# A transformer kernel: operand halves made earlier and kept in DRAM, weight splits of the gate product moved one tile ahead, mLSTM row work spread over five slots

**Profile.** One profiled execution on the slowest core, in us unless ns is written; L12 is line 12 of the kernel. 1 busy time (PEld: TensorE's weight loads), 2 busy tenths in 40 slices (PEclk: granted clock), 3 DMA queues, 4 the chain that ended last, 5 costly groups with the idle time before them and its releaser, 6 DMA issues.

```text
span 2512.6 us, 29294 instructions
## 1 busy us (share of the span) xinstructions
PE 2458.7 (98%) x11538; PEld 1967.5 (78%) x11538; DVE 1488.9 (59%) x2466; ACT 1029.7 (41%) x1581; POOL 79.1 (3%) x115
## 2 busy tenths in 40 slices
PE   6999999999999999999999999999999999999999
PEld 4888887877867888887887788888677767888886
DVE  5886535776658333336564865634866759655337
ACT  4232234544546333333444433333645655333333
POOL 0000201000001000000100000000000000000000
PEclk8999999999999999999999999999999999999999
DMA  9555547432222333222321332224221203333231
GB/s 371 174 196 187 191 142 167 92 68 51 68 69 91 117 101 96 94 96 93 97 89 59 101 101 98 87 94 141 82 92 65 81 27 100 101 101 101 92 126 67
DMA packets 236296, 274.29 MB, mean 109 GB/s; under 512 B 8664, under 2 KB 222296, under 8 KB 235904
## 3 DMA queue, kind: packets, MB, share of 16 engines
q1 hardware_dynamic: 223296, 231.78, 29.9%
q0 software_dynamic: 11088, 37.46, 4.5%
q10 hardware_dynamic: 1776, 3.18, 0.3%
HBM read 263.98 MB, written 14.94 MB: 111 GB/s over the span
## 4 chain that ended last, share of the span: by engine, by line
PE 86%; DVE 7%; ACT 4%; issue 2%; DMA 0%; DVEq 0%; POOL 0%; ACTq 0%
PE G L2182 73%; PE X L2182 2%; PE G L2666 1%; PE X L2646 1%; PE G L2210 1%; DVE wl L1434 1%; PE G L2214 1%; PE G L2211 1%; DVE yl L1472 1%; DVE h L1540 1%; ACT yh L874 1%; PE G L2604 1%; PE X L2407 1%; PE X L2571 1%; PE X L2655 1%
## 5 line engine op out<-in xcount | busy, mean ns | idle before, releaser
L1434 DVE TENSOR_TENSOR wl<-raw,wh 128x1024 fp32r<-128x1024 f32 (+1 forms) x394 | 472.2, 1203 | 642.2 <-ACT wh L806 641.9
L806 ACT ACTIVATE wh<-raw 128x1024 fp32r<-128x1024 f32 (+1 forms) x394 | 405.9, 1036 | 747.6 <-PE G L2182 696.2
L2182 PE MATMUL G<-yh,wh 128*128 128x512 f32 x1696 | 680.1, 401 | 4.1 <-DVE yl L1452 2.1
L2182 PE MATMUL G<-yl,wh 128*128 128x512 f32 x1696 | 661.9, 390 | 0.0
L2182 PE MATMUL G<-yh,wl 128*128 128x512 f32 x1696 | 661.9, 390 | 0.0
L2182 PEld LDWEIGHTS G<-yh,wh 128*128 128x128 f32 x1696 | 319.2, 188 | 84.5 <-issue 18.8
L2182 PEld LDWEIGHTS G<-yl,wh 128*128 128x128 f32 x1696 | 319.0, 188 | 68.7
L2182 PEld LDWEIGHTS G<-yh,wl 128*128 128x128 f32 x1696 | 319.3, 188 | 64.8 <-issue 2.4
L2182 PE MATMUL G<-hidh,wh 128*128 128x512 f32 x704 | 274.0, 389 | 0.0
L2182 PE MATMUL G<-hidl,wh 128*128 128x512 f32 x704 | 273.9, 389 | 0.0
L2182 PE MATMUL G<-hidh,wl 128*128 128x512 f32 x704 | 273.9, 389 | 0.0
(11 more groups left out here) (387 smaller groups left out, 3204.5 us busy)
## 6 DMA issues: line engine op xcount, KB each, us to landing
raw<-in_ffn_w_in SPq DMA_DIRECT2D x44, 1024.0 KB, 4.9
raw<-in_ffn_w_gate SPq DMA_DIRECT2D x22, 1024.0 KB, 5.2
raw<-in_ffn_w_up SPq DMA_DIRECT2D x22, 1024.0 KB, 5.2
ada_c<-in_ada_w POOLq DMA_DIRECT2D x20, 1024.0 KB, 5.7
raw<-in_ffn_w_down SPq DMA_DIRECT2D x16, 1024.0 KB, 5.2
raw<-in_w_in SPq DMA_DIRECT2D x16, 1024.0 KB, 9.5
raw<-in_ffn_w_out SPq DMA_DIRECT2D x16, 1024.0 KB, 5.3
ada_z<-in_ada_w SPq DMA_DIRECT2D x14, 1024.0 KB, 10.9
```

Of the source, the lines that this page charges most:

```text
L806: nc.scalar.activation(place(wh), src, ACT.Copy).then_inc(hi, 1)
L1434: nc.vector.tensor_tensor(place(wl), src, f32(place(wh)), ALU.subtract).then_inc(lo, 1)
L2182: ins = nc.tensor.matmul(bank, a, b, start=first and i == 0, stop=last and i == 2)
```

**Old kernel.**

- median of 3 runs: 2514.18 us (2512.03 to 2520.39)
- the profiled execution's own time: 2514.38 us
- span in the profile: 2512.6 us
- PE (TensorE matmul) busy: 2458.7 us (98%)
- PEld (weight load) busy: 1967.5 us (78%)
- DVE (VectorE) busy: 1488.9 us (59%)
- ACT (ScalarE) busy: 1029.7 us (41%)
- POOL (GpSimd) busy: 79.1 us (3%)
- mean granted clock of TensorE: 0.992

**Reference program.**

```python
def first_block(x, ...):
    y = rmsnorm(h, ffn1_pre_g[l]) * (1.0 + sc1) + sh1
    y = swiglu(y, ffn1_w_gate[l], ffn1_w_up[l], ffn1_w_down[l])
    h = h + FFN_RESIDUAL_WEIGHT * g1 * rmsnorm(y, ffn1_post_g[l])
    y = rmsnorm(h, mix_pre_g[l]) * (1.0 + sc2) + sh2
    y = token_mix(y, ...)              # mLSTM and HGRN2 heads, then @ w_out
    h = h + g2 * rmsnorm(y, mix_post_g[l])
    ...                                # the second FFN, as the first

# mLSTM: rows of log gates for each token
    log_f = jax.nn.log_sigmoid(gates[:, MLSTM_HEADS:])
    bcum = jnp.cumsum(lf, axis=-1)
    m_t = jnp.maximum(inter, jnp.max(d, axis=-1))
    h = num / jnp.maximum(jnp.abs(den), jnp.exp(-m_t))[..., None]

def second_block(x, p, ...):
    for i in range(DEPTH_2):
        ...                            # attention, then the convolved FFN
        gate = jax.nn.sigmoid(rms_norm(x, g[4]) @ ple_w_gate[i])
        x = x + gate * (p[i] @ ple_w_proj[i])
```

**Modification.** Three edits. First, the halves of layer 1's `p` and of its projection weights are no longer made behind the mixer: `later_halves` loads three blocks of 128 x 1024 during the first FFN's down product, ScalarE and GpSimd split them, and six halves of 512 KB are stored to DRAM; `load_halves` brings them back at the end of the mixer, by GpSimd's DMA queue. Second, in the gate stage the weight split behind tile t is that of tile t + 5 of the ring in place of t + 4, and the last split behind the loop falls away. Third, the mLSTM rows are made in slots 16 to 20 in place of 17 and 18, with waits at the start of the next slot, and TensorE's row matmuls wait for the running maximum (`row_max`) and no longer for the clipped row behind it (`row_done`); ScalarE's exponential of that row moves from slot 19 to slot 21. Declarations of semaphores are left out.

```diff
@@ -99,9 +99,15 @@
         with ExitStack() as c:
             yo_att = sb("yo_att", [P, KT, S], F32, c)
+        with ExitStack() as c:
+            sb("under_later", [P, 4, S], F32, c)
+            later_h = sb("later_h", [P, D], F32R, c)
+            later_l = sb("later_l", [P, D], F32R, c)
         yh = sb("yh", [P, KT, S], F32R)
         with ExitStack() as c:
             p32 = sb("p32", [P, 2, S], F32, c)
+            sb("under_later_32", [P, 4, S], F32, c)
+            later_32 = sb("later_32", [P, D], F32, c)
         with ExitStack() as c:
...
@@ -536,7 +545,9 @@
         PHL = ((hidl[:, 4:6, :], hidl[:, 6:8, :]), (hidh[:, 8:10, :], hidh[:, 10:12, :]))
         PW = ((flat(mqk[:, 4:8, :]), flat(hidh[:, 0:4, :]), flat(hidl[:, 0:4, :])),
-              (flat(att[:, :, :]), flat(hidl[:, 10:14, :]), flat(hidl[:, 18:22, :])))
+              (None, flat(hidl[:, 10:14, :]), flat(hidl[:, 18:22, :])))
+
+        LATER = ((2, 0), (5, 0), (7, 1))
         HALVES = (slice(0, D), slice(D, 2 * D))
@@ -586,6 +597,7 @@
         skew_dram = nc.dram_tensor("rpb_skew", (16 * 16, 8, 15 * 32), F32, kind="Internal").ap()
         rpb_dram = nc.dram_tensor("rpb_rows", (16, 16, 15, 32), F32, kind="Internal").ap()
+        later_dram = nc.dram_tensor("later_halves", (3, 2, P, D), F32R, kind="Internal").ap()
         proj_dram = nc.dram_tensor("proj_rows", (2, P, KT, S), F32, kind="Internal").ap()
...
@@ -639,16 +645,11 @@
                 if n == UB["ffn0"] + 2 * J + 10:
                     sp.wait_ge(lev_ready, 1)
-                    load_p(0)
-                if n == UB["mixo"] + 2:
-                    sp.wait_ge(done, BB["mixo"])
-                    load_p(1)
+                    sp.dma_start(p32[:, :, :], A["pT"][0].rearrange("(k p) t -> p k t", p=P)).then_inc(p_in, 16)
                 if n == UB["mix"] + 1:
                     sp.wait_ge(done, BB["ffn0"] + GU + 20)
-                    load_pw(0)
-                if n == UB["ffn1"]:
-                    sp.wait_ge(nd_mm, 8)
-                    load_pw(1)
+                    sp.dma_start(PW[0][0].rearrange("p (k n) -> p k n", n=D), cols(A["ple_w_proj_2"][0], 0, D))\
+                        .then_inc(p_in, 16)
                 if n == UB["mix"] + 4:
@@ -707,19 +708,42 @@
                     pool.dma_start(dbias[:, x % 2, :], src).then_inc(dbias_in[x % 2], 16)
 
-            def p_lower(layer):
-                pool.wait_ge(ph_ready, layer + 1)
-                ph, pl = PHL[layer]
+            def lower_halves():
+                pool.wait_ge(pw_hi, 1)
+                ph, pl = PHL[0]
                 nc.gpsimd.tensor_tensor(flat(pl), flat(p32[:, :, :]), f32(flat(ph)), ALU.subtract)\
-                    .then_inc(pl_ready, 1)
-
-            def pw_lower(layer):
-                if layer:
-                    pool.wait_ge(mt_mm, NH)
-                src, upper, lower = PW[layer]
+                    .then_inc(pw_lo, 1)
+                src, upper, lower = PW[0]
                 for i, c in enumerate(HALVES):
-                    pool.wait_ge(pw_hi, 2 * layer + i + 1)
+                    pool.wait_ge(pw_hi, i + 2)
                     nc.gpsimd.tensor_tensor(lower[:, c], src[:, c], f32(upper[:, c]), ALU.subtract).then_inc(pw_lo, 1)
+
+            def load_halves():
+                pool.wait_ge(half_out, 96)
+                pool.wait_ge(nd_mm, 2 * NH)
+                for i, to in enumerate(PHL[1]):
+                    pool.dma_start(flat(to), later_dram[2, i]).then_inc(halves_in, 16)
+                pool.wait_ge(mt_mm, NH)
+                pool.wait_ge(o_ready, 2 * NH)
+                for i, to in enumerate(PW[1][1:]):
+                    for k in range(2):
+                        pool.dma_start(to[:, HALVES[k]], later_dram[k, i]).then_inc(halves_in, 16)
+
+            def later_halves():
+                pool.wait_ge(done, BB["ffn0"] + GU)
+                for r in range(3):
+                    if r < 2:
+                        pool.dma_start(later_32[:, :], A["ple_w_proj_2"][1][r * P:(r + 1) * P, :])\
+                            .then_inc(later_in, 16)
+                    else:
+                        pool.dma_start(later_32.rearrange("p (k t) -> p k t", t=S),
+                                       A["pT"][1].rearrange("(k p) t -> p k t", p=P)).then_inc(later_in, 16)
+                    pool.wait_ge(later_hi, r + 1)
+                    nc.gpsimd.tensor_tensor(later_l[:, :], later_32[:, :], f32(later_h[:, :]), ALU.subtract)\
+                        .then_inc(later_lo, 1)
+                    pool.wait_ge(later_lo, r + 1)
+                    pool.dma_start(later_dram[r, 0], later_h[:, :]).then_inc(half_out, 16)
+                    pool.dma_start(later_dram[r, 1], later_l[:, :]).then_inc(half_out, 16)
 
@@ -735,6 +759,7 @@
                                bass.AP(band.tensor, band.offset + 40 + q, [[BIAS_ROW, 16], [64, 15], [1, 32]]))\
                     .then_inc(rpb_out, 16)
+            later_halves()
 
@@ -745,16 +770,14 @@
                     pool.dma_start(rows_skew, rows_dram.rearrange("h (a s) -> h a s", a=1)
                                    .broadcast_to([8, P, BIAS_ROW])).then_inc(rows_skew_out, 16)
-                    p_lower(0)
-                    pw_lower(0)
+                    lower_halves()
                 if e == 3:
                     for n in range(NH * TT):
                         pool.wait_ge(wexp, n + 1)
                         w = C2[:, n % 2, 0:P]
                         nc.gpsimd.affine_select(out=w, in_=w, compare_op=ALU.is_ge, fill=0.0, base=0,
                                                 pattern=[[1, P]], channel_multiplier=-1).then_inc(wdiag, 1)
-                    p_lower(1)
-                    pw_lower(1)
+                    load_halves()
                 if e == 7:
@@ -805,18 +828,21 @@
                 nc.scalar.activation(place(wh), src, ACT.Copy).then_inc(hi, 1)
 
-            def p_upper(layer):
-                act.wait_ge(p_in, 16 * (layer + 1))
-                if layer:
-                    act.wait_ge(nd_mm, 2 * NH)
-                else:
-                    act.wait_ge(done, BB["ffn0"] + GU + 20)
-                nc.scalar.activation(flat(PHL[layer][0]), flat(p32[:, :, :]), ACT.Copy).then_inc(ph_ready, 1)
-
-            def pw_upper(layer, i):
-                act.wait_ge(pw_in, 16 * (layer + 1))
-                src, upper, _ = PW[layer]
+            def p_upper():
+                act.wait_ge(p_in, 32)
+                act.wait_ge(done, BB["ffn0"] + GU + 20)
+                nc.scalar.activation(flat(PHL[0][0]), flat(p32[:, :, :]), ACT.Copy).then_inc(pw_hi, 1)
+
+            def pw_upper(i):
+                act.wait_ge(p_in, 32)
+                src, upper, _ = PW[0]
                 nc.scalar.activation(upper[:, HALVES[i]], src[:, HALVES[i]], ACT.Copy).then_inc(pw_hi, 1)
+
+            def later_upper(r):
+                act.wait_ge(later_in, 16 * (r + 1))
+                if r:
+                    act.wait_ge(half_out, 32 * r)
+                nc.scalar.activation(later_h[:, :], later_32[:, :], ACT.Copy).then_inc(later_hi, 1)
 
@@ -938,16 +964,20 @@
                         q, ch = divmod(s, 3)
                         last = s == 11 and t == 1
+                        if f == 0 and (s, t) in LATER:
+                            later_upper(LATER.index((s, t)))
                         if f == 0 and s == 10:
                             if t == 0:
-                                p_upper(0)
+                                p_upper()
                             else:
-                                pw_upper(0, 0)
-                                pw_upper(0, 1)
+                                pw_upper(0)
+                                pw_upper(1)
                         if not last:
                             split_hi(b + 4)
                         if f == 0 and s == 6 and t == 0:
                             setup()
+                        if f == 0 and s == 8 and t == 0:
+                            act.wait_ge(half_out, 96)
                         if ch == 2:
@@ -958,14 +988,8 @@
                         split_hi(BB[name] + b + 4)
                     out_tile(e, b, BB[name] + b, TB[name] + b, yo)
-                    if name == "mixo" and b == 3:
-                        p_upper(1)
                     if 4 <= b < 7:
                         split_hi(BB[name] + b + 4)
-                    if name == "mixo" and b in (4, 5):
-                        if b == 4:
-                            act.wait_ge(o_ready, 2 * NH)
-                        pw_upper(1, b - 4)
                 root(e)
@@ -1146,7 +1170,7 @@
                         st.do(nc.scalar.activation(t, t, ACT.Exp, scale=-1.0))
                         nc.scalar.activation(t, t, ACT.Ln, bias=1.0).then_inc(row_l, 1)
-                    if s == 19:
+                    if s == 21:
                         act.wait_ge(row_done, 1)
@@ -1295,8 +1319,8 @@
                             turn_back(e, 0)
```

(49 more changed lines are left out.)

**Forecast.** TensorE was taken to bound the kernel, so only its idle stretches and the low clock behind them could be won. Gains of 6, 5 to 6 and 2 us were summed to 13 us, giving 2501 us, between 2495 and 2508.

**Effect.** The kernel needs nearly the same time, 0.17% more.

The changed kernel takes 2519.82 us (median, 2517.51 to 2522.8) against 2514.55 us for the kernel before, beside it: a ratio of 1.0017, 95% interval 1.0011 to 1.0024. It is 5.3 us slower, where 13 us less were forecast. The profiled executions are 3.2 us apart (spans of 2512.6 and 2515.8 us).

What follows compares the result with a forecast made beforehand.

Steps and rivals of the forecast that it cites:

- The step that failed: Under the first FFN: three added splits and 4.5 MB of traffic lie where TensorE has weights four tiles ahead.
- The rival that was named: First FFN: ScalarE waits for stores to DRAM, TensorE starves three times by some 10 us; 2524 us; chance of slower 0.03.
- The 6 us behind the mixer: Behind the mixer's output product: halves made earlier cover TensorE's 4.9 us wait; clock costs up to 1.9 us more; 6 us.
- The 2 us of the mLSTM rows: mLSTM rows: TensorE's 1.5 us wait for a head's pair, with half of that window's clock loss; 2 us.
- The 5 to 6 us of the gate stage: Layer 0's gate stage: split a tile earlier ends a wait up to 3.8 us; clock loss up to 3.7; 5 to 6 us.

Runs made afterwards that it cites:

- the cured one: The changed kernel with the eight copies to rpb_skew issued first and the second and third block of later halves split earlier: 2503.32 us, ratio 0.9952.

**Why the prediction was wrong.**

The main cause of the measured outcome: the new work was put ahead of older DMA copies in GpSimd's program, and so moved them into the busiest stretch of weight loads. Eight copies of 480 KB went from 308 to 384 us and one of 4 MB from 373 to 388 us. Beside them the weight load that TensorE came to wait for took 26.8 us in place of 13.1, TensorE stood 14.5 us in front of the norm's sums behind the first FFN, and with the low clock that followed it was 16.5 us late. This was shown from both sides. The kernel before, with only those copies held back, took 2529.2 us in place of 2514.7. And the changed kernel took 2503.3 us with the eight copies put back and two blocks of the halves split 11 and 17 us earlier, which cleared the 4 MB copy, although all the added work was still there. Putting back the times of the copies alone was not enough: with both issued as before and the blocks left in place, the last store queued behind the 4 MB copy and the kernel took 2516.9 us.

- **The step that failed** was the one that weighed the added work: three splits and 4.5 MB of traffic under the first FFN would lie where TensorE has weights four tiles ahead, and cost nothing. What was missing is the order: a function of loads, waits and stores holds everything behind it in the same engine's program, and what stood behind it was 7.8 MB of copies. That term is +16.5 us. Where the blocks were split clear of the copies, the work did cost as little as forecast (a wait of 1.1 us).
- **The rival that was named** for a slower kernel, 2524 us with ScalarE waiting for the stores to DRAM, is not what happened: those stores landed in 2.9 to 4.8 us. That its time is near the 2519.8 measured is luck, and its own terms, three times 10 us less the 13 gained, give 2531 and not 2524. Its mechanism did appear when the 4 MB copy was put in front of the last store: that store took 20.2 us and ScalarE stood 11.1 us for it.
- **The 6 us behind the mixer** were right. The accumulation's operation is back at 0.69 us, from up to 2.91 us beside GpSimd's subtractions; the wait of 4.9 us is gone and the granted clock of 765 to 812 us is 1.00 in place of 0.96, which are its two levels of 2.4 GHz and, for part of the stretch, 1.2 GHz. From the mixer's output product to the second FFN's opening TensorE took 6.5 us less, and 6.5 to 6.6 in every run with this edit. The Trainium skill, "SBUF — State Buffer", section "Who interferes with whom", says that a VectorE instruction with two SBUF inputs and a GpSimd one that reads SBUF contend for a pair of ports that only one of them can hold at a time; the stretched times agree.
- **The 2 us of the mLSTM rows** were 3.4 us, from layer 0's projection to the mixer's output product. The two readings behind the 2, a wait of 1.5 us and half of a clock loss of 3.5, add up to 3.2 and not to 2. The waits for a head's pair fell from 3.0 to 2.4 us in total, and the clock of 552 to 610 us is 1.00 in place of 0.94. How much of that clock loss comes back is not settled by the edit: five of the six other runs with the same rows code had 0.97 there, and the gain over all seven is 2.4 to 4.1 us.
- **The 5 to 6 us of the gate stage** were 2.0 us: 76.3 us from its sums to the next product's fourth tile became 74.3. Of these the edit's own share is 0.6 us, since two other runs with the same edit took 75.7 us, at a clock of 0.95 in place of 0.98. The wait for the weight split (3.84 us) became a wait of 3.87 us for the eviction of the PSUM bank that the same matmuls write. VectorE does that eviction just ahead of the old split, so only about 1 us was to be won there. A further 1.4 us came in layer 1, where the clock of 2000 to 2070 us rose from 0.95 to 0.98. In the two runs in which the gate stage took 75.7 us it stayed at 0.95 and this gain was absent, so it isn't shown to be the edit's; what decides it is open.

The gains were forecast as 13 us and measured as 13.3. That the sum fits is in part luck: the gate stage fell short by 3 us or more, and 0.5 us behind the mixer, 1.4 in the rows and 1.4 in layer 1, where nothing was forecast, made it up. With the blocks split earlier and the eight copies put back, the kernel took 2503.3 us, and with the weights' load on its own semaphore besides 2501.3 us, both within the range of 2495 to 2508.

Two things stay open. How the loss splits between the eight copies and the 4 MB one wasn't settled: putting back the eight alone gave 2514.0 us with a wait of 8.8 us left, and holding back the 4 MB copy alone, by 9 us, cost 5.9 us, but in the changed kernel the two and the third block's stores act on one another. And the semaphore shared by `p` and the weights had no effect in the changed kernel (2519.81 us with it split) and no effect clear of the spread, 2.0 us, in the cured one; with the eight copies alone put back it did stand on the chain of waits, and no run split it there.

**What to carry to other kernels.**

Before a block of loads, waits and stores is put into an engine's program, list what stands behind it in that program, with sizes and times: it will all be issued later, and a copy that nobody waits for can still hold up the loads that everybody waits for. Count a collision by the landing time of the loads beside it, not by bytes over the stretch, and read for each edge that is removed what ends right before it, since that is where the engine will stop next. If moving one copy gives back only part, look whether it now meets the next one: here two of three placements kept 8.8 and 10.5 us of wait, and the third 1.1.

**What the runs showed of the hardware.**

The 4 MB copy took 28.3 us with some 2.4 MB of weight loads beside it, and 43.4 us with some 7 MB beside it, about half of them the eight copies. Busy times, DMA share and GB/s in stretches of 5 us, with columns as above: the kernel before, with the 4 MB copy and one weight load in flight, and the changed kernel in the pile-up. The share adds up the times of packets, so it can pass 1.

```profile
380.00:385.00 5.00, 5.00 (x23) 4.13 (x22) 0.85 (x2) 1.06 (x1) 0.00 (x0) 1.00 0.55 212
```

```profile
386.00:391.00 5.00, 5.00 (x23) 4.15 (x23) 2.65 (x4) 2.75 (x4) 3.27 (x5) 1.00 1.03 344
...
401.00:406.00 5.00, 5.00 (x23) 4.13 (x22) 1.83 (x2) 1.58 (x2) 0.00 (x0) 1.00 1.06 287
```

The copies are issued by GpSimd and the weights by SyncE, and still the weights' landing went from 11.2 to 25.1 us (medians). The Trainium skill, "DMA: Bandwidth & Descriptors", section "Issuing engines are not separate DMA queues", says that all of them run on the same 16 engines; the trace agrees. In 380 to 385 us of the kernel before, 0.41 of the share of 0.55 is the 4 MB copy's queue and 0.14 the weight load's. The same page's "Rules for kernel authors" says that a transfer whose outermost dimension is below 16 is confined to at most that many engines, and this one's is 8; a share below one half agrees, and no run here changed the shape.

Idle time of TensorE cost more than itself here. Behind 14.5 us of idle the norm's sums took 6.8 us to the next stage in place of 4.8, the granted clock of 420 to 440 us being 0.66. And a clock gain isn't an edit's until it repeats: with the same gate code behind the same wait of 3.9 us, the mean clock of the stage was 0.98 in four traces and 0.95 in two, which is 1.4 us.
